# One 512-column matmul for two 256-column ones, and a second add on VectorE, in the residual products of half 1

**Trace summary.** The page is one execution under the profiler, slowest core; times in us unless marked ns, Lnnn a source line. Parts: engine busy times, 40 slices in busy tenths (PEclk is TensorE's granted clock), DMA queues, the critical chain, the costliest instruction groups (busy, mean ns, idle before and its releaser), DMA issues.

```text
span 2911.9 us, 43347 instructions
## 1 busy us (share of the span) xinstructions
PE 2322.7 (80%) x16288; PEld 1705.0 (59%) x16288; DVE 1942.7 (67%) x4242; ACT 969.9 (33%) x1648; POOL 1060.4 (36%) x1028
## 2 busy tenths in 40 slices
PE   7988986997055555666748888768999999999998
PEld 4767775555010111111737777625778899986998
DVE  3464776489966666776897777764545676664665
ACT  4444565321000000001324333323433554454544
POOL 0000000054777777776464765576552000000000
PEclk7999998999589889878869999968999999997999
DMA  7332111299999999999888999999998445551564
GB/s 299 120 134 76 45 38 62 75 367 370 409 409 409 409 409 409 409 409 399 288 308 321 409 408 408 409 354 382 381 408 314 138 160 189 189 174 37 181 189 145
DMA packets 221135, 804.41 MB, mean 276 GB/s; under 512 B 24448, under 2 KB 27776, under 8 KB 219008
## 3 DMA queue, kind: packets, MB, share of 16 engines
q0 software_dynamic: 147456, 536.94, 47.2%
q1 hardware_dynamic: 73472, 264.71, 25.5%
HBM read 799.45 MB, written 2.10 MB: 275 GB/s over the span
## 4 chain that ended last, share of the span: by engine, by line
PE 36%; DMA 22%; DVE 15%; issue 4%; POOL 2%; ACT 1%; SPq 0%; POOLq 0%; DVEq 0%; ACTq 0%
DMA pe_ring<-in_v,pe_vidx 11%; PE ps L1825 9%; PE ps L1826 8%; PE ps L1827 8%; DVE pe_ring L2547 7%; PE ps L1765 5%; DMA pe_ring<-in_u,pe_idx 4%; DMA pe_more<-in_v,pe_vidx 3%; DVE la_w_lo L2595 2%; PE ps L1719 2%; DMA la_v<-in_u,pe_idx 1%; PE ps L1904 1%; POOL pe_ring L1706 1%; PE ps L1930 1%; PE ps L1913 1%
## 5 line engine op out<-in xcount | busy, mean ns | idle before, releaser
L1765 PE MATMUL ps<-pe_ring,pe_spot 128*32 128x512 f32 x1596 | 408.8, 731 | 197.5 <-DMA pe_ring<-in_v,pe_vidx 185.6
L1825 PE MATMUL ps<-la_h_hi,la_w_hi 128*128 128x256 f32 x1856 | 533.2, 287 | 32.5 <-DVE la_w_lo L2595 23.2
L1700 POOL DMA_INDIRECT pe_ring<-in_u,pe_idx x424 | 448.5, 1058 | 223.6 <-issue 97.7
L1826 PE MATMUL ps<-la_h_lo,la_w_hi 128*128 128x256 f32 x1856 | 525.4, 283 | 0.0
L1827 PE MATMUL ps<-la_h_hi,la_w_lo 128*128 128x256 f32 x1856 | 525.1, 283 | 0.0
L2192 ACT ACTIVATE la_w_hi<-la_w_raw 128x1024 fp32r<-128x1024 f32 (+1 forms) x368 | 379.8, 1034 | 320.7 <-DMA la_w_raw<-in_down 91.3
L2595 DVE TENSOR_TENSOR la_w_lo<-la_w_raw,la_w_hi 128x1024 fp32r<-128x1024 f32 (+1 forms) x368 | 439.7, 1195 | 69.0 <-ACT la_w_hi L2192 68.3
L1706 POOL DMA_INDIRECT pe_ring<-in_v,pe_vidx x399 | 411.5, 1031 | 203.5 <-issue 100.6
L1825 PEld LDWEIGHTS ps<-la_h_hi,la_w_hi 128*128 128x128 f32 x1856 | 356.5, 192 | 69.3 <-DVE la_w_lo L2595 32.8
L2547 DVE CUSTOM_DVE_ANT_0 pe_ring<-pe_ring,ps 128x1024 f32<-128x1024 f32 x254 | 301.1, 1218 | 117.5 <-DMA pe_ring<-in_u,pe_idx 115.2
L1826 PEld LDWEIGHTS ps<-la_h_lo,la_w_hi 128*128 128x128 f32 x1856 | 353.8, 191 | 0.4
(11 more groups left out here) (377 smaller groups left out, 3832.5 us busy)
## 6 DMA issues: line engine op xcount, KB each, us to landing
la_w_raw<-in_gate SPq DMA_DIRECT2D x88, 512.0 KB, 4.4
la_w_raw<-in_up SPq DMA_DIRECT2D x88, 512.0 KB, 4.3
la_w_raw<-in_down SPq DMA_DIRECT2D x64, 448.0 KB, 5.3
la_w_raw<-in_a_in SPq DMA_DIRECT2D x40, 512.0 KB, 4.4
wring<-in_w_in SPq DMA_DIRECT2D x32, 512.0 KB, 4.1
la_w_raw<-in_down SPq DMA_DIRECT2D x32, 512.0 KB, 3.7
xT<-in_w_mod_rows SPq DMA_DIRECT2D x8, 1024.0 KB, 5.0
hT<-in_w_mod_rows SPq DMA_DIRECT2D x8, 1024.0 KB, 5.3
```

What stands on the lines that cost most here:

```text
L1700: pool.indirect_dma_start(row(n), None, io["u"], bass.IndirectOffsetOnAxis(idx[:, t, j:j + 1], 0)).then_inc(land[GATHERS[n][0]], 16)
L1765: return pe.matmul(ps[PER * grp:PER * grp + PER, half, :], spot[:, j // TOKENS % 2, grp, lo:lo + PER], row(n)[:, half * 512:(half + 1) * 5 ...
L1825: pe.matmul(slot(n), parts_hi[:, n % SPLIT, i, :], hi[:, k, :], start=first, stop=False)
L1826: pe.matmul(slot(n), parts_hi[:, n % SPLIT, i, :], lo[:, k, :], start=False, stop=False)
```

**Timings so far.**

| what | value |
|---|---|
| time, median of 3 runs | 2919.71 us (2919.38 to 2922.43) |
| profiled execution, its own time | 2913.8 us |
| its span in the trace | 2911.9 us |
| PE busy over the span | 2322.7 us (80%) |
| DVE busy over the span | 1942.7 us (67%) |
| 2300 to 2912 us: PE / DVE / ACT busy | 583.24 / 391.42 / 305.69 us |
| same stretch: PE idle for `la_w_lo` (line 2595) | 7.8 us in 8 waits, the longest 1.0 us |
| same stretch: PE idle for `la_h_lo` (line 2600) | 1.3 us in 1 wait |
| same stretch: `add_x` (line 2629) | 64 instructions, mean 421 ns |

**Task.**

```python
# x: (512, 1024) float32
x = x + conv_or_attention_out(x) @ w_out          # a_out in layer 0, b_out in layer 1
h = rmsnorm(x, g)
x = x + (silu(h @ w_gate) * (h @ w_up)) @ w_down  # both layers, hidden width 22 * 128
```

**Patch.** For half 1 alone, in the products whose result is added to x, each chunk takes one matmul over `b_hi` and `b_lo` side by side (512 columns, the whole bank) with the high weights, and one of 256 columns with the low weights into the first half of the bank. `b_hi` and `b_lo` already lie next to each other in one buffer. `add_x` then adds the second half of the bank to x, waits for that, and adds the first half. The views of `hT` and `yT` are declared as pairs. Half 0 and all other products stay as they were.

```diff
+    h_both, b_both = [within(holder, f"la_{x}", 0, [P, 2, KC, HT], F32R) for holder, x in (("hT", "h"), ("yT", "b"))]
+    (h_hi, h_lo), (b_hi, b_lo) = [[x[:, side, :, :] for side in range(2)] for x in (h_both, b_both)]
...
+    def beside_slot(n):
+        return ps[:, BANK[n], HT:2 * HT]
...
+            def part(n, i, k, hi, lo, first, last, both=None):
+
+                if both is not None:
+                    if first:
+                        pe.matmul(ps[:, BANK[n], :], parts_hi[:, n % SPLIT, i, :], both[:, :, k, :], start=True, stop=False)
+                    mm = pe.matmul(slot(n), w_lo[:, n % RAW, i, :], hi[:, k, :], start=False, stop=False)
+                    if not first:
+                        mm = pe.matmul(ps[:, BANK[n], :], parts_hi[:, n % SPLIT, i, :], both[:, :, k, :], start=False, stop=last)
+                    return mm
                 pe.matmul(slot(n), parts_hi[:, n % SPLIT, i, :], hi[:, k, :], start=first, stop=False)
                 pe.matmul(slot(n), parts_hi[:, n % SPLIT, i, :], lo[:, k, :], start=False, stop=False)
                 return pe.matmul(slot(n), w_lo[:, n % RAW, i, :], hi[:, k, :], start=False, stop=last)
...
@@ feed_forward, "out" steps, and project_out
+                    both = b_both if p else None
...
             def add_x(p, n, k):
                 dve.wait_ge(st_used, n + 1)
                 x = xT[:, k, p * HT:(p + 1) * HT]
+                if p:
+                    late(dve.tensor_tensor(x, beside_slot(n), x, ALU.add))
                 dve.tensor_tensor(x, slot(n), x, ALU.add).then_inc(freed(n), 1)
```

More of the change, by code:

```diff
@@ L1302, in program @@
     best, pos = within("la_w_hi", "pe_best", 6 * T + 6 * 64, [P, PAIR, TOPK]), within("la_w_hi", "pe_pos", 6 * T + 6 * 64 + 32, [P, PAIR, TOPK], U32)
-    h_hi, h_lo, b_hi, b_lo = [within(holder, f"la_{x}", at, [P, KC, HT], F32R) for holder, x, at in
-                              (("hT", "h_hi", 0), ("hT", "h_lo", KC * HT), ("yT", "b_hi", 0), ("yT", "b_lo", KC * HT))]
+    h_both, b_both = [within(holder, f"la_{x}", 0, [P, 2, KC, HT], F32R) for holder, x in (("hT", "h"), ("yT", "b"))]
+    (h_hi, h_lo), (b_hi, b_lo) = [[x[:, side, :, :] for side in range(2)] for x in (h_both, b_both)]
     w_raw, w_lo = within("wring", "la_w_raw", 0, [P, RAW, KC, P]), within("wring", "la_w_lo", 0, [P, RAW, KC, P], F32R)
@@ L1821, in taken @@
                     pe.wait_ge(st_free[BANK[n]], FREED[n])
-            def part(n, i, k, hi, lo, first, last):
+            def part(n, i, k, hi, lo, first, last, both=None):
[6 more added lines that the diff above has]
+                    return mm
                 pe.matmul(slot(n), parts_hi[:, n % SPLIT, i, :], hi[:, k, :], start=first, stop=False)
@@ L1827, in part, with product @@
                 return pe.matmul(slot(n), w_lo[:, n % RAW, i, :], hi[:, k, :], start=False, stop=last)
-            def product(n, hi, lo, chunks=range(KC), arrived=None):
+            def product(n, hi, lo, chunks=range(KC), arrived=None, both=None):
                 taken(n)
@@ L1834, in product, with opening @@
                         arrived(i)
-                    mm = part(n, i, k, hi, lo, i == 0, i == len(chunks) - 1)
+                    mm = part(n, i, k, hi, lo, i == 0, i == len(chunks) - 1, both)
                 mm.then_inc(st_used, 1)
-            def opening(n, hi, lo, beside, arrived, order=None, chunks=range(KC), held=None, sums=None):
+            def opening(n, hi, lo, beside, arrived, order=None, chunks=range(KC), held=None, sums=None, both=None):
                 order = order if order is not None else range(len(chunks))
@@ L1847, in opening @@
                             arrived(at)
-                        part(n + u, i, chunks[i], hi, lo, at == 0, False)
+                        part(n + u, i, chunks[i], hi, lo, at == 0, False, both)
                     if u == begun[0] and sums is not None:
@@ L1853, in opening @@
                     if u in begun:
-                        part(n + u, order[-1], chunks[order[-1]], hi, lo, False, True).then_inc(st_used, 1)
+                        part(n + u, order[-1], chunks[order[-1]], hi, lo, False, True, both).then_inc(st_used, 1)
                     else:
-                        product(n + u, hi, lo, chunks)
+                        product(n + u, hi, lo, chunks, both=both)
                     if u:
@@ L1979, in feed_forward @@
                         beside.rest()
+                    both = b_both if p else None
                     if last:
-                        opening(n, b_hi, b_lo, beside, lambda at: pe.wait_ge(b_lo_in, b + which[0] + at + 1), chunks=slots)
+                        opening(n, b_hi, b_lo, beside, lambda at: pe.wait_ge(b_lo_in, b + which[0] + at + 1), chunks=slots, both=both)
                     for j in range(BANKS if last else 0, KC):
                         beside()
-                        product(n + j, b_hi, b_lo, slots, (lambda at: pe.wait_ge(b_lo_in, b + which[0] + at + 1)) if j == 0 else None)
+                        product(n + j, b_hi, b_lo, slots, (lambda at: pe.wait_ge(b_lo_in, b + which[0] + at + 1)) if j == 0 else None, both)
                         if last and j >= BANKS and p == 0:
@@ L1993, in project_out @@
                 before = out_chunk(p, block_, OUT_ORDER[p][block_][0])
-                opening(n, b_hi, b_lo, beside, lambda at: pe.wait_ge(b_lo_in, before + at + 1), OUT_ORDER[p][block_], held=6 - p)
+                both = b_both if p else None
+                opening(n, b_hi, b_lo, beside, lambda at: pe.wait_ge(b_lo_in, before + at + 1), OUT_ORDER[p][block_], held=6 - p, both=both)
                 for j in range(BANKS, KC):
                     beside()
-                    product(n + j, b_hi, b_lo)
+                    product(n + j, b_hi, b_lo, both=both)
                     if p == 0:
```

**After the run.** New time over old: 1.0023, so close to no change.

| | before | with the change |
|---|---|---|
| median | 2920.66 us (2913.41 to 2928.97, 36 runs) | 2927.26 us (2922.84 to 2932.84, 36 runs) |
| profiled execution, its own time | 2913.8 us | 2925.06 us |
| its span in the trace | 2911.9 us | 2923.1 us |

The ratio is 1.0023, with a 95% interval of 1.0018 to 1.0028: the change makes the kernel 6.6 us slower (0.23%). It was forecast at 2925.5 us. The profiled execution of the kernel before was one of its fastest (its runs go from 2913.41 us up), so the two traces differ by more than the medians do, 11.2 us.

What follows compares the result with a forecast made beforehand. It took TensorE to set the pace in half 1, with VectorE falling behind where a norm follows: -3.1 + 8 + 1 = about +6 us, so 2925.5 us, 8 times in 10 between 2919.5 and 2931.

Steps and rivals of the forecast that it cites:

- The saving: Half 1, TensorE: one 512-column matmul for two of 256 saves about 6.5 ns, over 480 chunks 3.1 us, all on the path.
- The size of a second add: VectorE, half 1: a dependent second operation starts 0.53 us after the first, so each of 64 adds grows by 0.53 us.
- Where no norm follows it is hidden: First two "out" groups of each feed-forward: VectorE has room, so the second adds' 0.53 us each is hidden.
- VectorE no longer catches up: Both projections and layer 0's last down: at 2.73 us a product VectorE stays behind TensorE's 2.8; 8 us in all.
- a slack that it did not work out: Three places ahead of a norm: eight adds cost up to 4.2 us each; 2.7 us taken, for slack in front.
- VectorE already runs without a gap at 2.20 us a product: Both projections and layer 0's last down, before the change: VectorE has no gap, at 2.20 us a product.
- the prediction's counter-argument: Existing waits for ScalarE and loads absorb second adds; 0.5 us lost at four openings and end; about 2919 us; within 0.2%: 0.45.
- The end: Last down and final norm of half 1: the second add costs 0.5 us at each, 1 us in the sum.
- VectorE starts behind after the opening and catches up: Blocks before a norm, before the change: VectorE starts behind, catches up by 0.6 us a product against TensorE's 2.8.

**Why the prediction was right.**

The kernel became 6.6 us slower because VectorE, not TensorE, sets the end of the blocks that a norm waits for, and the change gives it a second add of 0.45 us in each of their products. With the second adds alone (and the old matmuls) the kernel took 2926.77 us against 2919.88; with the wide matmuls alone 2915.62 us; with the whole change only in the blocks that a norm follows 2927.45 us; with it only in the other blocks 2916.71 us.

- **The saving was put at 3.1 us, all of it on the path; it was about 2, and 1.3 of it on the path.** The prediction took 6.5 ns for each of 480 chunks, from matmuls of 512 columns at 228 ns in the first stage and of 256 at 117.4 ns. In the first down group of half 1, whose pace is TensorE's in both kernels, the adds of seven products took 17.31 us before (2445.53 to 2462.84) and 17.11 with the change (2450.19 to 2467.30): 4.1 ns for each of 49 chunks, 2.0 us for 480. But some 160 of these chunks lie in the blocks behind their opening, where the adds go by VectorE. The other 320 give 1.3 us.
- **What a matmul fewer saves.** The Trainium skill, "TensorE: Matmul & The Clock Gate", section "Back-to-back issue gap", gives an isolated matmul as its columns at 2.4 GHz and 2.5 ns more, so that one matmul fewer would save 2.5 ns, an estimate of 1.2 us in all. The matmuls here stand in a dense stream, not isolated, and the trace has 4.1 ns a chunk.
- **The size of a second add was put at 0.53 us, and was 0.45.** VectorE starts the second add 0.45 us after the first, and what follows 0.34 us after that. 0.53 us was read from two operations that share a buffer, but also await another event.
- **"Where no norm follows it is hidden" held.** In the middle down groups the adds keep TensorE's pace, and with the second adds alone they stood 2.47 us apart, as before.
- **"VectorE no longer catches up" held, at half the price.** The prediction charged 2.7 us at each of three blocks, 8 us in all: up to 4.2 us for eight adds, less a slack that it did not work out. From first to last product the blocks grew by 0.85, 0.55 and 1.98 us, and the first second add lies ahead of that, 0.45 us each: 1.3, 1.0 and 2.4 us, 4.7 in all. The step "VectorE already runs without a gap at 2.20 us a product" was true of the last products alone. Within the blocks VectorE had waited 2.6, 3.0 and 1.7 us for ScalarE's high part of a weight; with the change it waits 0.64 us in each. Eight second adds of 0.45 us are 3.6 us, and 1.9, 2.4 and 1.0 us of them went into that idle time. The block with the least of it, the layer 1 projection, lost the most. This is the slack that the prediction's counter-argument had named (waits for ScalarE absorb second adds).
- **The end was put at 1 us.** The last down group, from first to last product, took 0.28 us more, and the final sum waits for one second add, 0.45 us: 0.7 us.
- **Not foreseen.** The growth of the blocks is measured with the wide matmuls in it, so only the saving outside them comes off: 4.7 + 0.7 - 1.3 = 4.1 us of the 6.6 (7.1 in half 1 of the two traces). At the q products of layer 1 TensorE's wait for the low part of the keys' input rose from 0.40 to 1.12 us, 0.7 us; it is 1.2 us in the other two kernels with all 64 second adds, and 0.4 us where only the blocks ahead of a norm have them. The rest is TensorE's clock, and most of it can't be put down to the change. After the longer wait behind the second projection the matmuls ran at half rate for a while, in the change and in two of the three other kernels with second adds there, and in none of the four without; the stretch from the sum of squares to the next wait for a weight took 8.89 us against 7.71, 1.2 us. Against that, the trace of before has such a stretch behind its first projection, 1.3 us, where the change has none, so that between these two traces the two cancel. In the attention of layer 1 two stretches (between the first two waits of its transposes, and from the last of them to the first add of the projection) took 21.9 us with the change against 20.1; but they took 20.3 to 20.5 us in the three other kernels with second adds ahead of a norm, and 20.1 to 20.3 in those without. How much of this is the change's in the mean of all runs, one trace of each kernel can't say.

So the mechanism was right, and the closeness of the forecast of 2925.5 us is in part luck. The blocks and the end were put 3.6 us too high (9 for 5.4), the saving on the path 1.8 us too high (3.1 for 1.3), which works the other way, and some 2.5 us that were absent from the sum filled the rest.

Relieving VectorE elsewhere in the blocks, by adding squares over 16 columns in place of 256, took the change to 2920.73 us beside 2921.12 before, and the kernel before to 2916.27. The step "VectorE starts behind after the opening and catches up" was thus too kind to the kernel before: it catches up with TensorE's last product at most, and what follows that product is VectorE's in any case.

**What to carry to other kernels.**

An engine that is busy two thirds of the time can still set the end of every block behind which the next work has to wait: cost an added operation there at its full start-to-start time, less the idle time in the same block that it can fill (here eight adds of 0.45 us cost 1.0 to 2.4 us a block), and elsewhere at nothing. If work is moved from one engine to another to save a few ns per instruction, do it block by block: here it gave time where no norm follows (2916.71 us) and lost it where one does (2927.45 us). To see which block is which, look at whether the receiving engine has gaps in its timeline just ahead of the hand-over, and try a cheaper version of something else that it does there.

**What the runs showed of the hardware.**

Two VectorE adds of 128x256 where the second waits for the first started 0.45 us apart, while operations without such a wait followed after 0.34 us (2718.38 after 2718.04), though each takes 0.42 us. The Trainium skill, "VectorE: DVE Perf Modes", section "The DRAIN you can't avoid", reports that eight tensor copies took as long with a semaphore after each as with one after the last, so that the semaphore cost nothing extra. Here the add that waits for the one before starts 0.11 us later than an operation that doesn't; no run has the same pair of adds without the wait, so whether the wait or the kind of operation makes the difference is open.

TensorE's granted clock can fall to its lower level (1.2 of 2.4 GHz) for a few us after a wait of about two us in an otherwise full stretch. Busy time and granted clock (the column after POOL) from 2710 to 2740 us, before:

```profile
2710.00:2740.00 30.00, 28.40 (x235) 27.73 (x234) 19.93 (x34) 19.39 (x27) 0.00 (x0) 1.00 0.51 166
```

with the change:

```profile
2710.00:2740.00 30.00, 26.70 (x184) 24.57 (x183) 20.77 (x38) 19.31 (x29) 0.00 (x0) 0.94 0.46 146
```

and with the change only where a norm follows:

```profile
2710.00:2740.00 30.00, 26.47 (x177) 24.33 (x176) 20.89 (x40) 19.44 (x30) 0.00 (x0) 0.94 0.43 153
```

Ahead of the fall TensorE had sat idle for 0.30 and 1.79 us, 4.1 us apart. The same two waits, of the same length, stood at 2589.78 and 2593.92 us in the trace of the change, and no fall followed. Nor is a longer wait surer to bring one: behind the first projection the kernel before had a fall (granted clock 0.54 over 3.7 us) after a wait of 1.92 us, and the change had none after 2.94 us. Such a wait makes it possible, not certain. It then adds 1.2 to 1.5 us, more than the second add that lengthened the wait.
